# An encoder layer on eight cores: weight slots opened earlier, and cross keys and values in turns

**Profiler page.** One profiled execution on the slowest core, in us unless ns is written; L12 is line 12 of the kernel. 1 busy time (PEld: TensorE's weight loads), 2 busy tenths in 40 slices (PEclk: granted clock), 3 DMA queues, 4 the chain that ended last, 5 costly groups with the idle time before them and its releaser, 6 DMA issues.

```text
span 620.0 us, 6239 instructions; the slowest of 8 cores (616.8 to 620.0 us)
## 1 busy us (share of the span) xinstructions
PE 529.7 (85%) x2462; PEld 277.5 (45%) x2462; DVE 181.6 (29%) x284; ACT 186.4 (30%) x311; POOL 57.8 (9%) x71
## 2 busy tenths in 40 slices
PE   4999899999999999999999998677577666786755
PEld 3876566666675665555634443122122121232211
DVE  3594627558644882344130000000000000000000
ACT  4571757674636672333121111000000010000000
POOL 1114003011401330022020000000000000000000
PEclk9999999999999999999999999999999999989999
DMA  8999999999877799999999999999999999999995
GB/s 231 336 329 343 331 332 310 336 338 335 282 227 263 244 336 346 328 335 343 342 337 332 317 336 341 354 327 336 320 342 350 337 318 344 327 343 349 341 317 186
DMA packets 29525, 198.71 MB, mean 320 GB/s; under 512 B 3336, under 2 KB 4232, under 8 KB 6328
## 3 DMA queue, kind: packets, MB, share of 16 engines
q1 hardware_dynamic: 28080, 195.31, 93.6%
q0 software_dynamic: 752, 2.27, 1.4%
q10 hardware_dynamic: 664, 0.73, 0.4%
HBM read 197.38 MB, written 0.92 MB: 320 GB/s over the span
## 4 chain that ended last, share of the span: by engine, by line
PE 44%; DMA 37%; ACT 2%; issue 1%; DVE 1%; POOL 1%; SPq 0%; ACTq 0%; DVEq 0%
DMA raw_R<-in_w_gate_up 26%; PE acc L715 19%; PE acc L703 7%; PE acc L704 6%; PE acc L705 6%; DMA raw_R<-in_w_down 5%; DMA raw_X<-in_w_down 5%; PE acc L728 1%; PE aux L734 1%; PE aux L815 1%; POOL sq L568 1%; ACT w_hi L1211 0%; PE aux L745 0%; DVE w_lo_R L1580 0%; PE aux L807 0%
## 5 line engine op out<-in xcount | busy, mean ns | idle before, releaser
L715 PE MATMUL acc<-raw_R,x2T 128*64 128x512 f32 x544 | 126.4, 600 | 33.3 <-DMA raw_R<-in_w_gate_up 33.3
L703 PE MATMUL acc<-w_hi,xT 128*128 128x512 f32 x252 | 102.8, 408 | 1.9 <-DVE w_lo_R L1580 1.8
L1580 DVE TENSOR_TENSOR w_lo_R<-raw_R,w_hi 128x1024 fp32r<-128x1024 f32 x63 | 77.8, 1249 | 73.7 <-ACT w_hi L1211 73.7
L704 PE MATMUL acc<-w_lo_R,xT 128*128 128x512 f32 x252 | 98.8, 392 | 0.0
L705 PE MATMUL acc<-w_hi,xT 128*128 128x512 f32 x252 | 98.5, 391 | 0.0
L715 PEld LDWEIGHTS acc<-raw_R,x2T 128*64 128x64 f32 x544 | 35.9, 136 | 113.1 <-issue 69.7
L1554 DVE TENSOR_TENSOR hT<-gate,acc 128x256 f32<-128x256 f32 x11 | 4.6, 421 | 229.4 <-ACT gate L1185 229.4
L1211 ACT ACTIVATE w_hi<-raw_R 128x1024 fp32r<-128x1024 f32 x63 | 64.6, 1050 | 13.3 <-DMA raw_R<-in_w_in 6.9
L1180 ACT ACTIVATE accs<-acc,rs 128x512 f32<-128x512 f32 x22 | 15.1, 687 | 148.8 <-PE acc L715 143.4
L703 PEld LDWEIGHTS acc<-w_hi,xT 128*128 128x128 f32 x252 | 47.4, 188 | 25.6 <-issue 13.0
L705 PEld LDWEIGHTS acc<-w_hi,xT 128*128 128x128 f32 x252 | 47.3, 188 | 10.5
(11 more groups left out here) (209 smaller groups left out, 416.1 us busy)
## 6 DMA issues: line engine op xcount, KB each, us to landing
raw_R<-in_w_gate_up SPq DMA_DIRECT2D x64, 1024.0 KB, 32.9
raw_R<-in_w_in SPq DMA_DIRECT2D x37, 1024.0 KB, 24.6
raw_R<-in_w_out SPq DMA_DIRECT2D x16, 1024.0 KB, 9.7
raw_X<-in_w_gate_up SPq DMA_DIRECT2D x16, 1024.0 KB, 34.9
raw_R<-in_w_down SPq DMA_DIRECT2D x16, 1024.0 KB, 33.5
raw_W<-in_w_gate_up SPq DMA_DIRECT2D x8, 1024.0 KB, 33.8
raw_R<-in_xk_w SPq DMA_DIRECT2D x4, 1024.0 KB, 5.5
raw_R<-in_xv_w SPq DMA_DIRECT2D x4, 1024.0 KB, 12.5
```

The lines of the kernel that those rows point to most:

```text
L703: pe.matmul(to, x_h, hi[:, k, :], start=first, stop=False)
L704: pe.matmul(to, x_h, lo[:, k, :], start=False, stop=False)
L715: mm = pe.matmul(bank(g)[k * T:(k + 1) * T, :], stationary(g, tiles[n]), raw_of(c)[:, k, :], start=i == 0, stop=n >= len(tiles) - KT)
L1580: dve.tensor_tensor(lo_of(c), raw_of(c), w_hi[:, n % RING].bitcast(F32), ALU.subtract).then_inc(lo_ready, KT)
```

**Old kernel.**

| what | value |
|---|---|
| measured, median of 3 runs | 626.28 us (623.34 to 626.46) |
| the profiled execution, its own time | 621.92 us |
| its span, slowest core | 620.0 us (all cores 616.8 to 620.0) |
| TensorE busy | 529.7 us, 85% |
| VectorE, ScalarE, GpSimd busy | 181.6, 186.4, 57.8 us |
| transfers | 198.71 MB, mean 320 GB/s |
| chain that ended last | PE 44%, DMA 37% |

**Computes.**

```python
h = rmsnorm(x, attn_norm)                      # x: 256 x 2048
q, k, v, xr, yr = split(h @ w_in)              # 2048 x 5120, five times 1024 columns
o_attn = diff_attention(qknorm(q), qknorm(k), v, bias, lam)   # 8 heads, block-causal
o_rnn = rmsnorm(rg_lru(conv(xr)) * gelu(yr))
x = x + concat(subln(o_attn), o_rnn) @ w_out   # 2048 x 2048
m = rmsnorm(mem, mem_norm)                     # 256 x 2048
kx, vx = rmsnorm(m @ xk_w), m @ xv_w           # 2048 x 512 each
qx = rmsnorm(rmsnorm(x) @ xq_w)                # 2048 x 512
x = x + softmax(qx @ kx.T) @ vx @ xo_w         # 512 x 2048
g, u = split(rmsnorm(x) @ w_gate_up)           # 2048 x 11264
return x + (silu(g) * u) @ w_down              # 5632 x 2048
```

**Modification.** The order from xk on: keys and values of the memory, and the output projection of the attention heads (oa), alternate in other portions, and xv begins earlier. The parts of eight weight chunks (`EARLY`: k0 and k1, 0 and 1; xk 4 to 7) are made at an earlier chunk number. The memory's high parts go to a ring of four pairs (`mem_h`, in the place of X0), its low parts over the raw memory in its slot (`mem_l`), so `xT` is used no more after v1: X1 to X3 open as v1 proceeds, and each memory half keeps its slot for longer. `v`, `aT` and `os` have other places, with which R11 and R12 open earlier. The memory is loaded and split later, its mean is taken later, and GpSimd adds the squares of the streams x2 and x3 part by part as they come.

```diff
-ORDER += _k[:4] + chunks("oa0")[:2] + _k[4:5] + chunks("oa1")[:2] + _k[5:6] + chunks("oa0")[2:] + _k[6:7] + chunks("oa1")[2:]
-ORDER += _k[7:] + chunks("oa2") + _v[:1] + chunks("oa3") + _v[1:3] + chunks("xq") + _v[3:]
+_oa = [chunks(f"oa{_j}") for _j in range(4)]
+ORDER += _k[:4] + _oa[0][:2] + _v[:2] + _oa[1][:2] + _oa[0][2:] + _k[4:6] + _oa[1][2:] + _v[2:4] + _oa[2] + _k[6:] + _oa[3]
+ORDER += chunks("xq") + _v[4:]
...
+EARLY = {AT["k0", 0]: FIRST["q0"] + 1, AT["k0", 1]: FIRST["q0"] + 2, AT["k1", 0]: AT["k1", 0] - 3, AT["k1", 1]: AT["k1", 0] - 2,
+         AT["xk", 4]: AT["xv", 1], AT["xk", 5]: AT["xv", 1] + 1, AT["xk", 6]: AT["xv", 3], AT["xk", 7]: AT["xv", 3] + 1}
+def split_at(c):
+    return [w for w in sorted(WIDE_AT) if EARLY.get(w, w) == c]
...
-MEM_C = [max(AT[("v1", j)], FIRST["v1"] + 6 + 2 * j) for j in range(KC)]
-MSS_C = LAST["xk"] - 4
-KMT_C = LAST["xk"] + 9
+MEM_C = [FIRST["xk"] - 8 + 2 * j for j in range(4)] + [AT["xv", j] + 2 for j in range(KC // 2)]
+MSS_C = LAST["xk"] + 1
+KMT_C = LAST["xk"] + 11
...
-         "R16": GATE_C[1] + HALF, "R11": OT_C[1] + 1, "R12": OT_C[1] + 1, "R13": XQ_C + 2,
-         **{n: LAST["xv"] for n in ("W0", "W1", "X0", "X1", "X2", "X3")}}
+         "R16": GATE_C[1] + HALF, "R11": AT_C[3] + 1, "R12": RSS_C, "R13": XQ_C + 2,
+         **{f"X{n}": AT["v1", 2 * n + 1] for n in (1, 2, 3)}, **{n: LAST["xv"] for n in ("W0", "W1", "X0")}}
...
-MEM_FROM = (FIRST["v1"] + 6, FIRST["v1"] + 14)
+MEM_FROM, MEM_UNTIL = (FIRST["xk"], AT["xk", 4]), (AT["xv", 3], LAST["xv"])
...
+        mem_l = [at(PLACES[s], f"mem_l{i}", [P, KD // 2, S], F32R) for i, s in enumerate(MEM_SLOT)]
+        mem_h = at(PLACES["X0"], "mem_h", [P, 4, KT, S], F32R)
...
-        oT, v, key_sq = work(28.75, "oT", [P, KD, T]), work(32.75, "v", [P, TB, NB]), work(32.75, "key_sq", [P, TB, NB])
-        lg, aT = work(36.75, "lg", [P, 2, 2, S]), work(40.75, "aT", [P, 2, 2, TB, T])
-        os, y_sq = work(42.75, "os", [P, 2, 2 * P]), work(42.75, "y_sq", [P, RT, T])
+        oT, v, key_sq = work(28.75, "oT", [P, KD, T]), work(4, "v", [P, TB, NB]), work(32.75, "key_sq", [P, TB, NB])
+        lg, aT = work(36.75, "lg", [P, 2, 2, S]), work(0, "aT", [P, 2, 2, TB, T])
+        os, y_sq = work(2, "os", [P, 2, 2 * P]), work(42.75, "y_sq", [P, RT, T])
...
-                    if c == MEM_C[j] + LEAD:
+                    if c == MEM_C[j]:
-                        act.wait_ge(w_used, AT[("v1", j)] + 1)
+                        act.wait_ge(w_used, AT["v1", 1] + 1 if j < 4 else AT["xv", j - 4] + 1)
```

More of the change, by code:

```diff
@@ L154 @@
 SUM_C = (AT["xr0", KC // 2] + 1, *(LAST["xr0"] + n for n in (1, 2, 3)))
-MEM_C = [max(AT[("v1", j)], FIRST["v1"] + 6 + 2 * j) for j in range(KC)]
-MSS_C = LAST["xk"] - 4
-KMT_C = LAST["xk"] + 9
+MEM_C = [FIRST["xk"] - 8 + 2 * j for j in range(4)] + [AT["xv", j] + 2 for j in range(KC // 2)]
+MSS_C = LAST["xk"] + 1
+KMT_C = LAST["xk"] + 11
 R2_C = [LAST[f"or{j}"] + 3 for j in range(4)]
-X2_C = [LAST[f"oa{j}"] + 2 for j in range(4)]
+X2_C = [LAST[f"oa{j}"] + 2 + j // 2 for j in range(4)]
 X3_C = [LAST[f"xo{j}"] + 2 for j in range(4)]
@@ L221 @@
     if _c in MEM_FROM:
-        _s, _before = _take(MEM_C[4 * len(MEM_SLOT) + 3] + 2, ("mem", len(MEM_SLOT)))
+        _until = MEM_UNTIL[len(MEM_SLOT)]
+        _s, _before = _take(_until, _until)
         MEM_SLOT.append(_s)
@@ L473, in open_slot @@
                         sp.wait_ge(aux_done[b], r + 1)
-                    if slot in ("R11", "R12"):
-                        b, r = AUX[("ot", 1)]
+                    if slot == "R11":
+                        b, r = AUX[("at", 3)]
                         sp.wait_ge(aux_done[b], r + 1)
+                        sp.wait_ge(tok_normed, 2)
+                    if slot == "R12":
+                        sp.wait_ge(y_summed, 2)
                     if slot == "R13":
@@ L481, in open_slot @@
                         sp.wait_ge(aux_done[b], r + 1)
-                    if slot[0] in "WX":
+                    if slot in ("X1", "X2", "X3"):
+                        sp.wait_ge(w_used, AT["v1", 2 * int(slot[1]) + 1] + 1)
+                    if slot in ("W0", "W1", "X0"):
                         sp.wait_ge(w_used, LAST["xv"] + 1)
[L485 to L490, removed]
                 else:
@@ L620, in _ @@
             powers("o0", "q1")
-            for j in range(KC):
+            for j in range(KC // 2):
                 add_squares(j, tok_sq, 2, mem_sq, mem_added)
-            powers("o1", "mem", "xk")
+            powers("o1")
+            for j in range(KC // 2, KC):
+                add_squares(j, tok_sq, 2, mem_sq, mem_added)
+            powers("mem", "xk")
             for i, names in enumerate((("x2", "xq"), ("x3",))):
-                pool.wait_ge(s_sq, 4 * i + 4)
-                fold(sq, KD, x_sum, s_summed)
+                for j in range(1, 4):
+                    pool.wait_ge(s_sq, 4 * i + j + 1)
+                    if j > 1:
+                        pool.wait_ge(pool_s, mine.n)
+                    pool.tensor_tensor(sq[:, 0:4, :], sq[:, 0:4, :], sq[:, 4 * j:4 * j + 4, :], ALU.add).then_inc(pool_s, mine.one())
+                pool.wait_ge(pool_s, mine.n)
+                fold(sq, 4, x_sum, s_summed)
                 powers(*names)
@@ L700, in wide @@
                     for b in range(TB):
-                        x_h, x_l = (xT[:, t, o + b * P:o + (b + 1) * P] for o in (0, LO))
+                        part = slice(b * P, (b + 1) * P)
+                        if g in ("xk", "xv"):
+                            x_h, x_l = mem_h[:, i % 4, k, part], mem_l[i // 4][:, KT * (i % 4) + k, part]
+                        else:
+                            x_h, x_l = xT[:, t, part], xT[:, t, LO + b * P:LO + (b + 1) * P]
                         to = acc[BANKS[g][b][0]][:, :]
@@ L1131, in steps @@
                         to_accs(f"yr{i}", dc(C_R2)[0:T])
-                    if c == LAST[f"v{i}"] + LEAD:
+                    if c == (LAST["v1"] + LEAD if i else KT_C[1] + LEAD + 1):
                         if i == 0:
-                            act.wait_ge(h_ready, 2)
+                            for u in range(2):
+                                read(("kt", 1, u))
                         else:
@@ L1139, in steps @@
                 if c == LAST["xk"] + LEAD:
+                    read(("pv", 1))
                     to_tok("xk", "mem")
@@ L1146, in steps @@
                 for j in range(KC):
-                    if c == MEM_C[j] + LEAD:
-                        act.wait_ge(w_used, AT[("v1", j)] + 1)
+                    if c == MEM_C[j]:
+                        act.wait_ge(w_used, AT["v1", 1] + 1 if j < 4 else AT["xv", j - 4] + 1)
                         act.wait_ge(mem_in[j // 4], 16)
-                        split_input(j, mem_pair(j), mem_hi, "mem_norm")
+                        for k in range(KT):
+                            act.activation(mem_h[:, j % 4, k, :], mem_pair(j)[:, k, :], ACT.Copy, scale=col("mem_norm", KT * j + k))\
+                               .then_inc(mem_hi, 1)
                         if j == 0:
@@ L1204, in _ @@
             for c in range(END):
-                if c in WIDE_AT and c > 0:
-                    n = WIDE_AT[c]
-                    act.wait_ge(loaded[LOADED[c][0]], LOADED[c][1])
+                for w in split_at(c):
+                    n = WIDE_AT[w]
+                    if n == 0:
+                        continue
+                    act.wait_ge(loaded[LOADED[w][0]], LOADED[w][1])
                     if n >= RING:
                         act.wait_ge(w_used, before[n - RING] + 1)
-                    act.activation(w_hi[:, n % RING], raw_of(c), ACT.Copy).then_inc(hi_ready, KT)
+                    act.activation(w_hi[:, n % RING], raw_of(w), ACT.Copy).then_inc(hi_ready, KT)
                 if c and c in X_C:
@@ L1503, in residual @@
                 if n == 0:
-                    dve.wait_ge(w_used, LAST["q1"] + 1)
+                    b, r = AUX[("ot", 1)]
+                    dve.wait_ge(aux_done[b], r + 1)
                     b, r = AUX[("r2", 3)]
@@ L1522, in steps @@
                 cross(c)
-                if c == MSS_C + LEAD:
+                if c == MSS_C + 2:
                     mean(("mss",), "mem")
                 for j in range(KC):
-                    if c == MEM_C[j] + LEAD:
-                        split_input(j, mem_pair(j), mem_hi, mem_lo, "mem_norm")
+                    if c == MEM_C[j]:
+                        dve.wait_ge(mem_sq, j + 1)
+                        for k in range(KT):
+                            t = KT * j + k
+                            dve.wait_ge(mem_hi, t + 1)
+                            dve.scalar_tensor_tensor(out=mem_l[j // 4][:, t % (KD // 2), :], in0=mem_pair(j)[:, k, :],
+                                                     scalar=col("mem_norm", t), in1=mem_h[:, j % 4, k, :].bitcast(F32),
+                                                     op0=ALU.mult, op1=ALU.subtract).then_inc(mem_lo, 1)
                 for j in range(4):
```

(10 more changed lines are left out.)

**Outcome.** The kernel needs nearly the same time, 0.46% more.

The changed kernel took 626.26 us (median of 20 runs), and the kernel before, run beside it, 623.75 us. The ratio is 1.0046, 95% interval 1.0031 to 1.0060: about 2.9 us slower.

What follows compares the result with a forecast made beforehand. The prediction took the stream of weights to set the end, with TensorE's time counting only where it frees slots: 626.3 us less 12 for earlier slots plus 1 for short waits gave 615.3, put at 615 us, range 609 to 623 us.

Steps and rivals of the forecast that it cites:

- What bounds the kernel: Whole kernel: the end comes when the weight stream ends; TensorE's time counts only where it also frees a slot.
- The early key parts: Key weights: parts made earlier remove TensorE's 1.8 us wait and shorten the slot-bound stretch, inside the same 14.9 us.
- The short waits at the turns of keys and values: Four memory tiles used in turns by keys and values: about 1 us of short waits set against the gain.
- The forecast's way to a slower kernel: xk and xv turns: late memory parts stall TensorE some 2 us at each of four, 630 us; slower 0.06.
- The slots: R11, R12, X1 to X3 open earlier: four or five slots at 3.1 us cover 12 to 15, about 12 kept.
- the 14.9 us of lost transfer time: Stream at 140 to 220 us, short of slots against 335 GB/s: 14.9 us lost, the most the change returns.
- The sum: Whole kernel: 626.3 - 12 + 1 = 615.3 us, put at 615 us; faster by over 0.5% at 0.87.

**Why the prediction was wrong.**

The main cause: two waits that the change put in front of TensorE, and the lower clock behind them, cost more than the earlier slots gave. With the first of them taken out, the second cut from 2.8 us to at most 1.0 us, and all the rest of the change kept, the kernel ran at 0.9896 of the kernel before (0.9873 to 0.9919), where the whole change ran at 1.0046. So the waits cost 0.0150, or 9.4 us of 623.75, and the rest of the change gives 0.0104, or 6.5 us.

- **What bounds the kernel (right).** The forecast said that the stream of weights sets the end, and that TensorE's time counts where it frees slots. With the parts of the first two k0 weight chunks made early in the kernel before, and nothing else changed, TensorE came 4.7 us late (median of the cores) to the attention steps at 208 us, and the kernel took 1.0086 of its time (1.0060 to 1.0112), 5.4 us: about one for one, though the stream ran at 340 GB/s when the delay arose. The delay was kept until the stream was short of slots, from 140 us on.
- **The early key parts (the step that failed first).** ScalarE and VectorE were to make the high parts and remainders of the key weights ahead of time. The forecast took from that the 1.8 us for which TensorE had waited for remainders, and charged nothing to it. Most of that wait did go (0.3 to 1.1 us were left, by core). But the new place in the queues, at the second chunk of q0, lies ahead of the landing of the k0 weights. ScalarE stood for 11.8 us on core 1, VectorE stood behind it with the mean square of x next in its queue, and TensorE waited 5.0 us for the scale of its own tokens and then ran from 60 to 70 us at a granted clock of 0.52, near its lower level of 1.2 GHz. With these parts alone put back the kernel took 0.9966 of before: they cost 5.0 us. The Trainium skill (TensorE: Matmul & The Clock Gate, "Part 1: The HAM clock gate") says that the array's default is the throttled state and that activity releases it; the trace agrees, full clock up to the 5.0 us stand and half of it for most of the next 10 us.
- **The short waits at the turns of keys and values (the term that was mis-sized).** Keys and values of the memory use four memory tiles in turns, and 1 us was set for short waits there. One wait in this part alone costs 3.3 us: ScalarE's queue has the memory parts that need the fourth value chunk (xv 3) to be done ahead of the half sum of oa1, whose turn TensorE has directly behind xv 3, and TensorE stands 2.8 us. With that turn two chunks later the longest such wait was 1.0 us and the ratio 0.9993. The forecast's way to a slower kernel was close to this, but not the same: stalls of 2 us at each of four turns because the memory parts come late. Here the memory parts are what stands in the way, and TensorE stands once. Smaller waits came on top: with both big ones dealt with, TensorE still fell 4.3 us behind the kernel before between 208 and 301 us. What these cost at the end was not measured.
- **The slots (right in kind, counted too high).** Four or five slots were to cover 12 to 15 us, 12 of them kept. Opened as late as before, inside the changed kernel, they cost 9.9 us (1.0206 beside 1.0046), so they do work. But X1 to X3 were first filled at 204, 217 and 228 us, while the kernel before was short from about 160 to 220 us, and the rest of the change needs slots too: without the early slots the stream fell to 282 and 279 GB/s at 220 to 260 us, where it had been undisturbed. The net of slots, order and the other parts is the 6.5 us above; of the 14.9 us of lost transfer time from 140 to 220 us, 5.3 us came back with both waits dealt with, and at most 0.7 us in the changed kernel as it is.
- **The sum.** 12 us of gain less 1 us of waits had to be 6.5 us of gain less 9.4 us of waits: 2.9 us slower, as measured. The two terms are themselves differences of measured ratios, so this closes by construction.

The gaps on TensorE, and what ended each, told more here than any sum by bytes. The Trainium skill (Perfetto Trace Analysis, "Optimization Strategy") advises to look for the gaps of the engine in question within the regime and for what updates the semaphore that it waits on; both stalls were found so, and one was removed and the other cut to a third by moving work to another chunk number.

**What to carry to other kernels.**

An instruction moved ahead in an in-order queue must not wait for anything that comes later than what stands behind it: before moving a weight's preparation forward, look up when the weight lands, not only when its result is needed, and look at the queue of every engine that takes part. Where buffers are short later on, a stall at a time when the stream is full can still cost its whole length, as 4.7 us of delay cost 5.4 us here. When a slot is "opened earlier", compare the time of its first fill with the stretch that was short, and count who holds a slot for longer in return.

**What the runs showed of the hardware.**

A stand of TensorE can cost more than its length. On core 1 a stand of 5.0 us was followed by a granted clock of 0.52 from 60 to 70 us: eight matmuls of one form took 1.94 us just before it and four took 1.97 us just behind it. On the eight cores, stands of 2.6 to 5.1 us were followed by 0.50 to 0.83 in that stretch. Whether a shorter stand has this effect differs from core to core. Behind the stand of 2.8 us the clock from 270 to 280 us was 0.83 on five cores and 1.00 on three. In the kernel before, the longest wait near 300 us was 1.0 us, and the clock from 300 to 310 us was 0.83 on three cores and 1.00 on five; from 50 to 100 us, where its longest wait was 1.5 us, it was 1.00 on all eight.
